# A two-block transformer kernel: 24 modulation tiles move from two gated branches into the near attention's projection

### Which function is being tuned?

```python
# first block, 512 tokens of width 1024
h = _rmsnorm(x, g_mix[l])
rq, rk, rv, rg, nq, nk, nv, xq, gate_logits = jnp.split(h @ w_in[l], split_points, axis=-1)
y_ret = _retention_branch(rq, rk, rv, rg, ret_decay_fwd[l], ret_decay_bwd[l], ret_norm_gain[l], w_ret_o[l])
y_na = _neighbourhood_attention(nq, nk, nv, na_rpb[l]) @ w_na_o[l]
y_xa = _memory_cross_attention(xq, _rmsnorm(mem, g_mem[l]), w_mem_kv[l]) @ w_xa_o[l]
g_ret, g_na, g_xa = jnp.split(jax.nn.sigmoid(gate_logits), N_BRANCHES, axis=-1)
x = x + (g_ret * y_ret + g_na * y_na + g_xa * y_xa) @ w_out[l]
...
# second block, layer l of 2
mod = (silu_c @ w_ada[l] + b_ada[l])[:, None, :]
mod_c = (silu_cc @ w_ada[l] + b_ada[l])[None, None, :]
```

### Which lines change?

The branches `na_out` and `xa_out` keep 20 modulation tiles each instead of 32, and `na_in` gets the other 24, two for each of its 12 output tiles. `ret_out` keeps its 32. The order of the half chunks in `na_in` is that of `ret_out` (weights, modulation, weights, three of modulation), and the two later branches have five modulation tiles for every two output tiles. The bias of `na_in`'s tiles is added together with that of `na_out`'s. The stream of the same 96 chunks is packed in the new order.

```diff
-BRANCH_FIRST = [12, 42, 70]
-def branch_halves(number):
-    if number == 0:
-        return KT * [True, False, True, False, False, False]
-    return 2 * (5 * [True, False, False, False] + [True, False])
+RET_OUT, NA_IN, NA_OUT, XA_OUT = range(4)
+ADA_FIRST = [12, 36, 54, 76]
+def ada_pattern(number):
+    if number in (RET_OUT, NA_IN):
+        return (KT if number == RET_OUT else 6) * [True, False, True, False, False, False]
+    return 4 * [True, False, True, False, True, False, False, False]
+def ada_tiles(number, m=None):
+    steps = [KT * [4], 12 * [2], 4 * [2, 3], 4 * [2, 3]]
+    first = sum(sum(s) for s in steps[:number])
+    if m is None:
+        return range(first, first + sum(steps[number]))
+    first += sum(steps[number][:m])
+    return range(first, first + steps[number][m])
...
-        def branch_dve(dve, tag, number):
+        def branch_dve(dve, tag, number, biases):
             for m in range(KT):
-                for t in range((number * KT + m) * ADA_STEP, (number * KT + m + 1) * ADA_STEP):
+                for t in ada_tiles(number, m):
                     modulate(dve, t)
...
-            branch_dve(dve, "ret_out", 0)
-            begin()
-            run_plain(dve, 1, "na_in")
+            branch_dve(dve, "ret_out", RET_OUT, ada_tiles(RET_OUT))
+            begin()
+            for m in range(12):
+                for t in ada_tiles(NA_IN, m):
+                    modulate(dve, t)
+                if m % 2 == 1:
+                    dve.wait_ge(*streamed.at("na_in", m, 0))
+                    d, s = na_store(m, 0, SEQ, ps[:, m % 8, :])
+                    nc.vector.tensor_copy(d, s).then_inc(*dve_moved.on("na_in", m))
...
-            branch_dve(dve, "na_out", 1)
+            branch_dve(dve, "na_out", NA_OUT, [*ada_tiles(NA_IN), *ada_tiles(NA_OUT)])
...
-            branch_dve(dve, "xa_out", 2)
+            branch_dve(dve, "xa_out", XA_OUT, ada_tiles(XA_OUT))
```

More of the change, by code:

```diff
@@ L52 @@
 ADA_TILES = LAYERS * 48
-ADA_STEP = ADA_TILES // (3 * KT)
 HALF_CHUNK = 8
@@ L135, in repeated @@
         s.n = n0 + step * trips
-BRANCH_FIRST = [12, 42, 70]
-def branch_halves(number):
-    if number == 0:
-        return KT * [True, False, True, False, False, False]
-    return 2 * (5 * [True, False, False, False] + [True, False])
+RET_OUT, NA_IN, NA_OUT, XA_OUT = range(4)
[11 more added lines that the diff above has]
+    return range(first, first + steps[number][m])
 def ada_halves():
     out = []
-    for number, first in enumerate(BRANCH_FIRST):
-        out += [2 * first + j for j, weights in enumerate(branch_halves(number)) if not weights]
+    for number, first in enumerate(ADA_FIRST):
+        out += [2 * first + j for j, weights in enumerate(ada_pattern(number)) if not weights]
     return out
@@ L795, in branch_dve @@
                 y = ps[:, (2 * m + 1) % 8, :]
-                if number == 0:
+                if number == RET_OUT:
                     nc.vector.tensor_tensor(mixed_sum[:, m, :], tmp[:, m % 2, :], y, ALU.mult)\
@@ L806, in branch_dve @@
                         .then_inc(*fused.on(tag, m, "sum"))
-            n, a = 2 * KT * ADA_STEP, number * KT * 2 * ADA_STEP
-            dve.wait_ge(*modulated.at(((number + 1) * KT) * ADA_STEP - 1))
+            n, a = 2 * len(biases), 2 * biases[0]
+            dve.wait_ge(*modulated.at(biases[-1]))
             flat = mods[:].rearrange("p a b -> p (a b)")[:, a:a + n]
@@ L2873, in _stream, with with_ada, branch @@
     gates = [w[:, 5120 + b * D:5120 + (b + 1) * D] for b in range(3)]
[L2874 to L2880, removed]
+    ada = np.concatenate([a["w_ada_2"][l] for l in range(LAYERS)], axis=1).T.reshape(ADA_TILES, P, KT, P).transpose(0, 2, 1, 3)
+    def with_ada(number, weights):
+        weights, rows = iter(weights.reshape(-1, HALF_CHUNK, P, P)), iter(ada[list(ada_tiles(number))])
+        return np.concatenate([next(weights) if own else next(rows) for own in ada_pattern(number)])
+    def branch(number, gate, y):
+        return with_ada(number, np.concatenate([_blocks(v[:, m * P:(m + 1) * P]) for m in range(KT) for v in (gate, y)]))
     out = [_blocks(w[:, 0:1024]), _side_by_side(w[:, 1024:1536]), _side_by_side(w[:, 1536:2048]),
-           _blocks(w[:, 2048:3072]), branch(0, a["w_ret_o"][0]), _blocks(w[:, 3072:4608]),
-           branch(1, a["w_na_o"][0]), _blocks(kvw[:, 0:512]), _side_by_side(kvw[:, 512:1024]),
-           _blocks(w[:, 4608:5120]), branch(2, a["w_xa_o"][0]), _blocks(a["w_out"][0])]
+           _blocks(w[:, 2048:3072]), branch(RET_OUT, gates[0], a["w_ret_o"][0]), with_ada(NA_IN, _blocks(w[:, 3072:4608])),
+           branch(NA_OUT, gates[1], a["w_na_o"][0]), _blocks(kvw[:, 0:512]), _side_by_side(kvw[:, 512:1024]),
+           _blocks(w[:, 4608:5120]), branch(XA_OUT, gates[2], a["w_xa_o"][0]), _blocks(a["w_out"][0])]
     for g in range(GROUPS):
```

### Where does the old version spend its time?

One profiled execution on the slowest core, in us unless ns is written; L12 is line 12 of the kernel. 1 busy time (PEld: TensorE's weight loads), 2 busy tenths in 40 slices (PEclk: granted clock), 3 DMA queues, 4 the chain that ended last, 5 costly groups with the idle time before them and its releaser, 6 DMA issues.

```text
span 3543.0 us, 32772 instructions
## 1 busy us (share of the span) xinstructions
PE 3298.2 (93%) x12026; PEld 2043.0 (58%) x12026; DVE 1357.9 (38%) x1963; ACT 888.1 (25%) x1559; POOL 678.5 (19%) x424
## 2 busy tenths in 40 slices
PE   7999989999799999799899989999989999889997
PEld 3444454543444444456455768888874655558886
DVE  2337258283200000405678561111133467641113
ACT  1110030110111101202456432121222146532222
POOL 0100020000000000100335412232210033434442
PEclk9999999999899999899999999999999999989999
DMA  4115306251689998511011101111111101112221
GB/s 160 60 59 218 115 24 228 105 214 62 243 321 325 323 325 318 184 54 42 18 34 47 48 36 60 59 71 59 59 48 67 48 17 44 42 66 94 92 94 58
DMA packets 68404, 402.10 MB, mean 113 GB/s; under 512 B 8736, under 2 KB 10144, under 8 KB 26320
## 3 DMA queue, kind: packets, MB, share of 16 engines
q1 hardware_dynamic: 58752, 364.16, 29.3%
q0 software_dynamic: 9552, 36.64, 2.7%
HBM read 369.04 MB, written 16.25 MB: 109 GB/s over the span
## 4 chain that ended last, share of the span: by engine, by line
PE 77%; DVE 9%; DMA 6%; issue 4%; ACT 2%; POOL 1%; SPq 0%; DVEq 0%; ACTq 0%; POOLq 0%
PE ps L647 14%; PE ps L1676 9%; PE ps L1678 9%; PE ps L1677 9%; PE ps L2189 7%; PE ps L763 6%; PE ps L1214 6%; DMA ring<-in_stream 5%; PE ps L2204 3%; DVE work L470 3%; PE ps L1200 3%; PE ps L733 2%; PE ps L676 2%; PE ps L1179 2%; PE ps L2099 1%
## 5 line engine op out<-in xcount | busy, mean ns | idle before, releaser
L1677 PE MATMUL ps<-arena_round 128*128 128x512 f32 (+1 forms) x1584 | 541.1, 354 | 0.0
L2040 POOL TENSOR_TENSOR arena_round<-ring,arena_round 128x1024 fp32r<-128x1024 f32 x148 | 355.6, 2404 | 716.2 <-ACT arena_round L1857 715.9
L647 PE MATMUL ps<-h,ring 128*128 128x512 f32 (+1 forms) x1152 | 429.2, 535 | 4.3 <-DVE mods L810 3.2
L1676 PE MATMUL ps<-h_round,arena_round 128*128 128x512 f32 (+1 forms) x1056 | 378.6, 358 | 13.1 <-DVE arena_round L581 12.9
L647 PEld LDWEIGHTS ps<-h,ring 128*128 128x128 f32 x1152 | 219.8, 191 | 213.8 <-issue 205.2
L2189 PE MATMUL ps<-ring,arena 128*128 128x512 f32 x736 | 332.1, 601 | 11.5 <-DMA ring<-in_stream 8.8
L1678 PE MATMUL ps<-h_round,arena_round 128*128 128x512 f32 (+1 forms) x1056 | 335.6, 360 | 0.0
L1677 PEld LDWEIGHTS ps<-arena_round 128*128 128x128 f32 x1584 | 298.5, 188 | 44.4
L1214 PE MATMUL ps<-work,arena 128*128 128x512 f32 (+1 forms) x560 | 272.5, 574 | 14.1 <-ACT work L1267 13.9
L1676 PE MATMUL ps<-arena_round 128*128 128x512 f32 x720 | 258.9, 360 | 8.5 <-DVE h_round L1772 4.5
L1200 PE MATMUL ps<-arena_round 128*128 128x512 f32 (+2 forms) x504 | 246.7, 563 | 6.3 <-ACT arena_round L1242 6.3
(11 more groups left out here) (301 smaller groups left out, 4162.7 us busy)
## 6 DMA issues: line engine op xcount, KB each, us to landing
ring<-in_stream SPq DMA_DIRECT2D x324, 1024.0 KB, 4.9
y_rows<-arena POOLq DMA_DIRECT2D x23, 512.0 KB, 7.2
arena<-arena SPq DMA_DIRECT2D x72, 96.0 KB, 2.2
arena<-arena SPq DMA_DIRECT2D x24, 192.0 KB, 3.0
x<-in_xT SPq DMA_DIRECT2D x4, 512.0 KB, 6.0
h_rows<-arena POOLq DMA_DIRECT2D x4, 512.0 KB, 3.6
arena<-in_trig POOLq DMA_DIRECT2D x2, 1024.0 KB, 5.6
arena<-arena SPq DMA_DIRECT2D x16, 128.0 KB, 2.4
```

The lines of the kernel that those rows point to most:

```text
L647: mm = pe.matmul(ps[:, banks[pi], 0:cn], w, rhs(k, c0, cn), start=(k == 0), stop=(k == K - 1))
L1676: pe.matmul(ps[:, banks[pi], 0:cn], wh, high[:, c0:c0 + cn], start=start, stop=False)
L1677: pe.matmul(ps[:, banks[pi], 0:cn], wh, low[:, c0:c0 + cn], start=False, stop=False)
L2040: nc.gpsimd.tensor_tensor(w_low[:, s, :], ring[:, c % RING, a:a + HALF * P], w_high[:, s, :].bitcast(F32), ALU.subtract).then_inc(low_spli ...
```

### How long did it take before?

| | |
|---|---|
| time, median of 3 runs | 3550.29 us (3550.23 to 3557.49) |
| profiled execution | 3544.87 us, span 3543.0 us |
| TensorE matmul busy | 3298.2 us, 93% |
| VectorE busy | 1357.9 us, 38% |
| ScalarE busy | 888.1 us, 25% |
| GpSimd busy | 678.5 us, 19% |
| mean granted clock of TensorE | 0.972 of full speed |
| modulation tiles (L784) | 192 instructions, 222.9 us busy, mean 1221 ns |
| branch matmuls (L763), those with `h` | 384 records, 170.3 us busy |

### Did it help?

New time over old: 0.9956, so close to no change.

| | before | after |
|---|---|---|
| time, median of 5 runs | 3550.29 us (3542.93 to 3557.49) | 3536.48 us (3530.66 to 3538.1) |
| profiled execution | 3544.87 us, span 3543.0 us | 3536.48 us, span 3534.6 us |
| TensorE matmul busy | 3298.2 us | 3297.2 us |
| VectorE busy | 1357.9 us | 1362.2 us |

The ratio after to before is 0.9956, 95% interval 0.9937 to 0.9975, that is 9 to 22 us less. The amounts of work are the same to a few us.

What follows compares the result with a forecast made beforehand. It took TensorE to bound the projection and first branch, VectorE the two later branches. Relieving those wins 11.5 us, the projection's added tiles cost 0 to 1 us, giving 3539 us, range 3534 to 3546.

Steps and rivals of the forecast that it cites:

- TensorE sets the time in the projection and the first branch, and waits in the other two: `na_in` 82.8 us with 82.64 busy, `ret_out` 110.3 with 110.10; `na_out` and `xa_out` last 89.6 and 90.2 us.
- 32 tiles, 74 us, and the gatings and sums make VectorE the bound of a branch: `na_out`, `xa_out`: 2.3 us per tile plus sixteen gatings and sums of about 0.65 us; 20 tiles would leave under 60 us.
- the ring, whose chunks it frees: In `na_out` and `xa_out`, the ring named beside VectorE, busy 83.5 us, as holding TensorE back; given no size of its own.
- 5.5 to 6 us for each branch, 11.5 us in all: Predicted gain of `na_out` and `xa_out` once they become TensorE's.
- the tail behind the last product: End of `na_out` and `xa_out`: the last gating and sum stay, the 1.14 us of tile work ahead goes.
- 6.8 and 7.4 us: `na_out` and `xa_out` at 89.6 and 90.2 us less `na_in`'s 82.8, before taking off the last gating and sum.
- the projection takes 24 tiles at 0 to 1 us: `na_in` hides 55 us of added VectorE tiles in 82.8 us, as `ret_out` did; 0 to 1 us added.
- The way to the other side: `na_in`: each of 12 column groups waits on landings, 1.2 us each, 14 us lost against 11.5 won, 3553 us; slower 0.03.

### Why was the prediction right, and the step of it that was wrong?

**The main cause.** In each of the two later branches the shared ring of three buffers came back to TensorE too late, because 32 modulation tiles stood between its twelve half chunks of weights. A buffer's turn is a 4.8 us landing, then TensorE's 6.9 us on half a chunk or VectorE's tiles, and then the wait for whatever stands ahead of those in the engine's order. With 22 chunks per branch such turns closed just behind TensorE's need, four times in the one branch and four in the other: it sat idle 0.5 to 1.9 us each time, and its busy time was 1.2 to 1.5 us longer in a branch for the same records. With 16 chunks per branch they close before it, and TensorE is busy 82.64 us without a wait. The branches fell from 90.6 and 91.1 us to 84.5 each, 12.7 us in one profiled execution of each kernel. That is most of the 13.8 us by which the kernel's median fell (3550.29 to 3536.48 us, ratio 0.9956, 0.9937 to 0.9975, that is 9 to 22 us). The number that shows it: with the changed stream and VectorE made to do its old 84 us of work per branch again, TensorE did not wait once inside, and the branches took 85.9 and 85.8 us. So 4.7 of 6.1 us in `na_out` and 5.3 of 6.6 in `xa_out` come from the new stream alone, which has fewer chunks and another order of their halves. The remaining 1.3 to 1.4 us are VectorE ending later than TensorE at the end of the branch.

**That TensorE sets the time in the projection and the first branch, and waits in the other two: right.** After the change its busy time is the same 82.64 us in the projection and in both branches.

**That 32 tiles, 74 us, and the gatings and sums make VectorE the bound of a branch: wrong.** This is the step that failed. VectorE's 84 us of work stood beside 82.6 of TensorE, and a sum that large looked like the bound. Cutting a tile's work nearly to half, with the stream left alone, gave 88.1 and 89.5 us, not 84.5; giving the old work back with the new stream gave 85.9 us, not 90. VectorE's sum does bound a branch, but at those 85.9 us. The work matters through the buffers that VectorE frees late, not as a sum. The prediction named "the ring, whose chunks it frees" beside VectorE's work, and then priced VectorE's work alone. The total came out since both roads end at the same place: whichever holds TensorE, its own 82.6 us and a short tail are what is left when it is taken away. That is luck: the change took chunks away together with the work. The same reasoning would have promised the same 11.5 us for lighter tiles in the old stream, where the branches gave 4.1.

**"5.5 to 6 us for each branch, 11.5 us in all": the size was a little small.** It was 6.1 and 6.6 us. The term that was mis-sized is the tail behind the last product. The forecast compared each branch with the projection, 6.8 and 7.4 us, and took 0.8 to 1.9 us off for the last gating and sum; the measured gains are 0.7 and 0.8 us below that difference. The windows of the branches that it used end 1.0 us before the next stage's first product, so that part of the old tail was not in them. Counted up to that product the branches took 8.0 and 8.5 us more than the projection's 82.65 us of matmuls, and a tail of 1.9 us stayed, which leaves the 6.1 and 6.6. TensorE's wait there was 2.06 us in `na_out` before and 1.88 after: the last tile's work that goes was worth 0.2 us. The time of 3539 us was 2.5 us above the measured 3536.48.

**That the projection takes 24 tiles at 0 to 1 us, its order of half chunks being that of the first branch: right in its cost.** It took 82.65 us of unbroken matmuls before and after. With 12 tiles in it, each half chunk of weights followed by one tile, the length was the same, so at half the tiles another order does as well. VectorE had been busy 5.5 of 82.8 us there, and is busy 63 now.

**The way to the other side, a 4.8 us landing that each of the projection's 12 output tiles waits for, 14 us lost: did not happen,** but its mechanism was the right one at the wrong place. Landings behind late releases are what the branches paid before the change.

**What did not explain it.** Each of these alone, in the kernel before, gave little: lighter tiles 2.5 and 1.6 us; loads of an eighth for the chunks with two tiles 0.9 and 1.5 us; an even spacing of TensorE's halves, on top of lighter tiles, nothing (88.4 and 89.2 us); VectorE two tiles ahead of the gating cost 1.2 and 0.7 us. A branch with nothing changed in it differed by 0.7 us between two traces, so the smallest of these say little by themselves. Lighter tiles with smaller loads gave 86.8 us. With the tiles ahead of the gating added the 22-chunk branch reached 84.5 us, the time of the change. So three things stood in one turn: VectorE's time per tile, the landing, and the gating ahead of the tile that holds the buffer. Sixteen chunks leave room for all three; which share each has in the old kernel depends on the others, so no fixed split of the 4.7 us is shown. Whether the tiles ahead would do with only one of the other two reliefs, and what a fourth buffer would give, was not run.

On the landing: full chunks of 1 MB landed in 4.8 us and those cut to 128 KB in 2.3. The Trainium skill, DMA: Bandwidth & Descriptors, section Anatomy of one DMA, in its table of two cost components, puts about 2.0 us of a transfer down as fixed and the rest as bytes over 436e9, in seconds. By that fit, which the page gives for transfers issued through GpSimd, an estimate for 1 MB is 2.0 + 1048576 / 436e3 = 4.4 us and for 128 KB 2.3 us. The traces agree for the small load and lie 0.4 us above for the large one, here issued through SyncE, and the measured 4.8 us is what counts. It also fits what the smaller loads did: an eighth of the bytes was still about half of the landing.

**The profiled spans** fell by 8.4 us only. The stages before the projection began later by 2.4 us, 1.4 of it in the first branch, whose first 4 us ran at a mean granted clock of 0.63, and the part behind the branches took 3.5 us more, with 5.7 us more of waits for the experts' weights. The same low clock in the first branch stands in traces of kernels in which nothing up to there was changed, and the part behind the branches took 2732.4 to 2739.5 us over ten traces of the same code. Executions of the kernel before ranged over 14 us. So this is not put down to the change.

### What carries over to other kernels?

When two engines share a ring, do not compare the sums of their work: follow one buffer through its turn (landing, use, wait for what stands ahead in the engine's order, next landing) and count how many such turns a stage needs while the busiest engine works. Work that can ride anywhere in a stream belongs where the engine that does it is idle and the stream is thin; here a stage with VectorE busy 5.5 of 82.8 us took 24 tiles for nothing. Lowering one cost in such a turn may bring little until the others are small too (here 2.5 us, 0.9 us and a loss of 1.2 us one by one in `na_out`, 6.1 us together), so test reliefs in pairs before a theory is dropped.

### What did the runs show that I had not expected?

- Two 1 MB loads issued 0.4 us apart landed 4.8 and 6.9 us after their issues; one by itself takes 4.8. DMA engines were busy only 66% of the branch before, and yet the second load's 6.9 us was just too long.
- Work moved ahead need not win: with VectorE two tiles ahead of its gatings the branches went from 90.6 and 91.1 to 91.8 us while VectorE had 84 us of work (the kernel's time did not change, ratio 1.0000), and the same edit won 2.3 us per branch once tiles and loads were light.
- VectorE at 84 us of work beside TensorE's 82.6 did not slow TensorE inside the stage, where 16 chunks brought the buffers back in time; it cost only the 1.4 us by which it ended later.
- TensorE's busy time itself was longer where it waited: 84.18 us for the 192 records that take 82.64 us without waits, at a granted clock of 1.00 in both. Of this, each wait brings 0.16 us because the last record before it is counted to its own end (3.60 us for eight records, where eight in a row begin 3.44 us apart), and 0.10 us because eight records behind a wait took 3.70 us. So a sum of idle times, 4.1 us in that branch, is less than what the waits cost.
